# Order of loads, value products and squares at the start of an encoder layer on eight cores

## The diff under test

The value products ahead of the first key product go from three to five, and the first of them stands directly behind its tile's transposes. In GpSimd's queue the tiles 1 to 5 come ahead of the keys' weights kA, tile 6 moves from the sync engine's queue to that one, behind kA, and kvB comes last. The row of ones that spreads the norm's gains is written by VectorE. ScalarE squares the keys before it copies the values of the second attention out of PSUM. `FRONT` is shifted accordingly.

```diff
-    NXP = 6
+    NXP = 7
@@
-    LEAD = 3
-    FRONT = {e: e + LEAD for e in range(13)}
-    FRONT.update({14: 16, 16: 17, 18: 18, 19: 19})
+    LEAD = 5
+    FRONT = {e: e + LEAD for e in range(10)}
+    FRONT.update({11: 15, 13: 16, 15: 17, 17: 18, 19: 19})
@@ pe_program
-        PE.wait_ge(s_setp, 4)
+        PE.wait_ge(s_scale, 1)
...
         x_turn(0)
-        for e in range(LEAD):
-            x_turn(e + 1)
+        v_group(0)
+        x_turn(1)
+        for e in range(1, LEAD):
+            if e > 1:
+                x_turn(e + 1)
             v_group(e)
+            if e == 1:
+                x_turn(2)
         for e in range(NE):
             if e in FRONT:
@@ dve_program, normalize(m)
+            if width(m) == 640:
+                DVE.wait_ge(s_vb, m)
@@
+        DVE.memset(onesrow[:], 1.0).then_inc(s_scale, 1)
         DVE.wait_ge(s_setp, 2)
@@ act_program, square(m)
-            if width(m) == 640:
-                ACT.activation(out=VB[:, m - 1, :, 0:64], ...).then_inc(s_vb, 1)
             if m >= 2:
                 ACT.wait_ge(s_red, m - 1)
             ACT.activation(out=sq[m % 2][:, 0:nh, 0:64], ..., func=AF.Square).then_inc(s_sq, 1)
+            if width(m) == 640:
+                ACT.activation(out=VB[:, m - 1, :, 0:64], ...).then_inc(s_vb, 1)
@@ pool_program
         load_x(0)
         load_w("vA", 0, 2)
+        load_x(1)
         load_w("vA", 1, 2)
-        POOL.memset(onesrow[:], 1.0)
...
-        load_x(1)
-        load_x(2)
-        load_w("kA")
+        for e in range(2, 4):
+            load_x(e)
...
         x_rstd(0)
-        load_x(3)
-        load_w("kvB")
-        x_rstd(1)
         load_x(4)
         load_x(5)
+        x_rstd(1)
+        load_w("kA")
+        load_x(6)
+        load_w("kvB")
         x_rstd(2)
@@ sp_program
-        x_load(6)
         x_load(7)
```

More of the change, by code:

```diff
@@ L486, in values_B @@
                 PE.wait_ge(s_vb, 18)
-                PE.wait_ge(s_scale, 3)
+                PE.wait_ge(s_scale, 4)
             else:
@@ L669, in h_scale @@
             if e == 0:
-                DVE.wait_ge(s_scale, 1)
+                DVE.wait_ge(s_scale, 2)
             DVE.scalar_tensor_tensor(out=hb[e % 4][:], in0=xt[e % 8][:], scalar=rsx[:, e:e + 1], in1=gvec[:],
@@ L898, in square @@
                 ACT.wait_ge(s_ones, 2)
-            if width(m) == 640:
-                ACT.activation(out=VB[:, m - 1, :, 0:64],
-                               in_=bank(proj_bank(m) + 1)[:, 128:256].rearrange("p (h d) -> p h d", d=64),
-                               func=AF.Copy).then_inc(s_vb, 1)
             if m >= 2:
@@ L907, in square @@
                            func=AF.Square).then_inc(s_sq, 1)
+            if width(m) == 640:
+                ACT.activation(out=VB[:, m - 1, :, 0:64],
+                               in_=bank(proj_bank(m) + 1)[:, 128:256].rearrange("p (h d) -> p h d", d=64),
+                               func=AF.Copy).then_inc(s_vb, 1)
         def turned(m):
@@ L912, in turned @@
             if m == 0:
-                ACT.wait_ge(s_scale, 2)
+                ACT.wait_ge(s_scale, 3)
             ins = ACT.activation(out=KAv[:, :, m // 2, :, m % 2, :],
```

## What the kernel has to compute

```
h  = RMSNorm(x)                                   # x: (2, 8192, 1024) float32
q_A, k_A, v_A, q_B, k_B, v_B, gate_A, gate_B = split(h @ W_in)
A  = neighbourhood_attention(norm(q_A), norm(k_A), v_A)      # 8 heads of 64
Bm = sliding_window_attention(norm(q_B), norm(k_B), v_B)     # 8 heads, 2 kv heads
y  = sigmoid(gate_A) * (A @ W_a) + sigmoid(gate_B) * (Bm @ W_b)
x  = x + y @ W_out
x  = x + SwiGLU(RMSNorm(x))                       # hidden width 2816
```

## Baseline

| | before |
|---|---|
| time, median of 3 runs | 973.79 us (lowest 971.8) |
| profiled execution, its own time | 974.33 us |
| its span on the slowest core (core 6) | 973.3 us (other cores from 962.8) |
| TensorE matmul busy | 936.5 us, 96% |
| VectorE, ScalarE, GpSimd busy | 392.6, 332.3, 254.6 us |
| chain that ended last | TensorE 84%, DMA 10% |

### One profiled run, no edit

One profiled execution on the slowest core, in us unless ns is written; L12 is line 12 of the kernel. 1 busy time (PEld: TensorE's weight loads), 2 busy tenths in 40 slices (PEclk: granted clock), 3 DMA queues, 4 the chain that ended last, 5 costly groups with the idle time before them and its releaser, 6 DMA issues.

```text
span 973.3 us, 16466 instructions; the slowest of 8 cores (962.8 to 973.3 us)
## 1 busy us (share of the span) xinstructions
PE 936.5 (96%) x5686; PEld 447.9 (46%) x5686; DVE 392.6 (40%) x601; ACT 332.3 (34%) x540; POOL 254.6 (26%) x310
## 2 busy tenths in 40 slices
PE   3799999999999999999899999999999999999998
PEld 1356554444554545444344444444444444444443
DVE  2366548656555555786653221111111111111111
ACT  1466546367777787022232210011100111011100
POOL 3277658834222232654431500000000000000000
PEclk9799999999999999999999999999999999999999
DMA  8678556478745953687779891200022000310012
GB/s 179 193 167 166 94 108 105 78 147 182 155 92 113 216 129 109 149 203 199 222 211 212 178 164 45 110 20 1 1 87 87 1 1 1 115 59 0 1 44 86
DMA packets 62978, 107.78 MB, mean 111 GB/s; under 512 B 21937, under 2 KB 37809, under 8 KB 62514
## 3 DMA queue, kind: packets, MB, share of 16 engines
q1 hardware_dynamic: 50658, 70.41, 24.0%
q0 software_dynamic: 12240, 36.31, 23.2%
HBM read 107.84 MB, written 27.83 MB: 139 GB/s over the span
## 4 chain that ended last, share of the span: by engine, by line
PE 84%; DMA 10%; DVE 2%; POOL 2%; issue 1%; ACT 1%; SPq 1%; DVEq 0%; POOLq 0%; ACTq 0%
PE ps L572 31%; PE ps L661 16%; PE ps L339 13%; PE ps L462 11%; DMA out<-xt 4%; DMA xt<-xe 3%; PE ps L542 3%; PE ps L414 2%; PE ps L479 2%; PE ps L438 1%; DMA gl<-gts 1%; POOL rstd L1088 1%; PE ps L495 1%; PE ps L526 1%; PE ps L518 1%
## 5 line engine op out<-in xcount | busy, mean ns | idle before, releaser
L572 PE MATMUL ps<-hT,WGU 128*128 128x512 bf16 x1408 | 306.0, 379 | 0.0
L572 PEld LDWEIGHTS ps<-hT,WGU 128*128 128x128 bf16 x1408 | 137.5, 98 | 165.2
L995 ACT ACTIVATE sgb<-ps 128x512 f32<-128x512 f32 x88 | 52.5, 597 | 359.6 <-PE ps L572 359.6
L799 DVE TENSOR_TENSOR uT<-ps,sgb 128x512 bf16<-128x512 f32 x88 | 60.9, 692 | 248.4 <-ACT sgb L995 248.4
L661 PE MATMUL ps<-WD,uT 128*128 128x512 bf16 x704 | 152.6, 379 | 0.0
L462 PE MATMUL ps<-hT,wgr 128*128 128x512 bf16 x512 | 133.0, 382 | 0.4 <-DVE qq L698 0.4
L661 PEld LDWEIGHTS ps<-WD,uT 128*128 128x128 bf16 x704 | 69.0, 98 | 83.0
L1088 POOL TENSOR_TENSOR rstd<-ssq,mhalf 128x10 f32<-128x10 f32 (+2 forms) x36 | 96.1, 2670 | 38.8 <-DVE ssq L685 38.8
L1103 POOL TENSOR_SCALAR sg<-th 128x512 bf16<-128x512 f32 x64 | 41.4, 650 | 134.4 <-ACT th L944 89.6
L871 DVE TENSOR_TENSOR x2t<-ps,x2t 128x1024 f32<-128x1024 f32 x16 | 19.6, 1225 | 131.4 <-PE ps L661 131.4
L462 PEld LDWEIGHTS ps<-hT,wgr 128*128 128x128 bf16 x512 | 39.5, 97 | 51.8 <-issue 19.3
(11 more groups left out here) (104 smaller groups left out, 942.5 us busy)
## 6 DMA issues: line engine op xcount, KB each, us to landing
xt<-xe SPq DMA_DIRECT2D x30, 512.0 KB, 5.8
WGU<-w_gu POOLq DMA_DIRECT2D x22, 512.0 KB, 9.2
gts<-sg SPq DMA_DIRECT2D x64, 128.0 KB, 3.9
gl<-gts SPq DMA_DIRECT2D x32, 256.0 KB, 5.8
out<-xt SPq DMA_DIRECT2D x16, 512.0 KB, 7.0
x2t<-out SPq DMA_DIRECT2D x16, 512.0 KB, 3.2
out<-x2t SPq DMA_DIRECT2D x16, 512.0 KB, 2.7
WD<-w_dn POOLq DMA_DIRECT2D x22, 256.0 KB, 19.6
```

Source lines behind the costliest of these rows:

```text
L572: ins = PE.matmul(bank(2 * s + half), lhsT=WGU[j][:, half, c, :], rhs=hT[:, c, u * 512:(u + 1) * 512], start=(c == 0), stop=(c == 7))
L799: DVE.tensor_tensor(out=uT[j][:], in0=bank(2 * s + 1), in1=sgb[s][:], op=ALU.mult).then_inc(s_u, 1)
L995: ACT.activation(out=sgb[s][:], in_=bank(2 * s), func=AF.Silu).then_inc(s_silu, 1)
```

## Timing with the edit

The edit hardly moved the run time (-0.41%).

The changed kernel took 967.80 us in the median of 8 runs (965.9 to 971.16), the kernel before 971.98 in 8 runs beside them: a ratio of 0.9959, 95% interval 0.9939 to 0.9979. That is 4.2 us or 0.4% less, between 2.0 and 5.9 us by the interval. A few executions of most kernels fell into a slower state (here one of the kernel before, 1139.7 us); they count in the medians, but not in ratios, intervals and means of spans. The profiled execution took 971.16 us by its own time, with a span of 970.1 us on its slowest core, which is core 1 this time.

A forecast was written before the change was run, and what follows sets the result against it. Data arrival was taken to bound the first 45 us. Gain 4.4 - 0.8 = 3.6 us, less 1.0 us for lone key steps, net about 2.6 us: 971.2 us, range 964.5 to 976.0.

The forecast's parts named there:

- the gain passes to the end: At the start: anything gained in TensorE's waiting there passes to the end one for one.
- arrivals bind the start: First 45 us: data arrival binds, DMA engines 0.83 busy, TensorE only 23.11 us; TensorE's waiting there can be won.
- the gain comes from five value products ahead of the first key product instead of three: Start: keys' weights behind tiles 2 to 5 put five value products first; 4.4 - 0.8 = 3.6 us gained before give-backs.
- 0.8 us later: End of the first key product: tile 6's chain ends it at about 44.6 us, against 43.86 before.
- TensorE hardly waits after 45 us: From 45 us on TensorE hardly waits, so only its waiting at the start can be won.
- Tile 6 holds the first key product: Start: the first key product stands behind tile 6's transposes; tile arrives at 31.6 to 37.5 us, likeliest 34, transposes 3.83 later.
- 6.78 us from those transposes to the next: From tile 6's transposes until the first key product is through and the next transposes begin: 6.78 us, as read before.
- Two tiles' products more stand ahead of the first key product: Start: two tiles' transposes and value products more stand ahead of the first key product, 2.2 us each, 4.4 us.
- Five lone key steps: Key steps with no value product: five instead of three, 5 x 0.91 instead of 3 x 1.19, 1.0 us more.
- Squaring first takes 0.28 us out of a lone step: ScalarE's chain in a lone key step: squaring before the copy removes the 0.28 us copy from the 1.19 us wait.
- The row of ones from VectorE moves nothing: Start: ones written by VectorE gain nothing, since tile 0's arrival sets that start.
- The sync queue's tiles could push tile 6 to 40 us: Rival: sync tiles take bandwidth, first key product ends near 50.6 us, time about 977 us, 0.3% slower; chance of slower 0.02.

## Review

### Why the prediction was right, and where its terms were off

**Main cause.** The order of loads made the gain. With the keys' weights behind tiles 2 to 5, TensorE has tiles to work on while those weights arrive: its waits for scaled tiles in the first 145 us fell from 18.2 to 11.1 us in the mean of the eight cores, and the first query product, right behind the stage, starts 4.15 us earlier (135.22 to 131.07 us, mean of eight cores in one execution each). The medians lie 4.18 us apart, the spans averaged over cores and executions 4.6 us, so the gain passes to the end, as was forecast. The interval is 2.0 to 5.9 us; that two of the figures agree so closely is chance. With the old loads and lead but the small parts kept (the first value product directly behind its tile, the ones from VectorE, the keys squared first), the kernel took 974.8 us against 973.4 before (ratio 1.0014, 0.9995 to 1.0033); with the new loads and the old lead it took 966.6 (0.9925, 0.9894 to 0.9956). The first holds nothing of the gain, the second all of it. The small parts are in both, so whether the new loads need them is not shown.

**Forecast and result.** 971.2 us was forecast, 2.6 us off 973.79; measured were 967.8, 4.2 us off 971.98. That arrivals bind the start, and that TensorE's waits there can be won, was right. That the gain comes from five value products ahead of the first key product instead of three was not: with the new loads and a lead of three the first query product started at 129.3 us, earlier than with five. Terms of the sum were mis-sized as well, in opposite directions: the first key product was through 2.3 us earlier, where 0.8 us later was forecast, and the key steps without a value product cost 2.3 us more, where 1.0 was. So the time is nearer to the forecast than its terms are, and that is luck; the stated range of 964.5 to 976.0 us also holds the kernel before. That TensorE hardly waits after 45 us does not stand in the row cited, which ends there, but the page bears it out: of 36.8 us without a matmul in the whole span, 21.9 lie in the first 45.

- *Tile 6 holds the first key product; likeliest arrival 34 us, 3.83 us from there to its transposes.* The path was right: squares of tile 6 start at 31.75 to 33.48 us, 32.5 in the mean, within the 31.6 to 37.5 us stated but 1.5 us ahead of the likeliest, and the 3.83 us came out on all eight cores to 0.01 us. With tile 6 loaded ahead of the keys' weights the first key product started at 36.85 us instead of 39.07.
- *6.78 us from those transposes to the next.* This term was mis-sized. It was read on one core, the slowest, where TensorE's granted clock was 0.50 (1.2 GHz) from 36 to 40 us; the mean of the eight cores was 6.05. After the change the step took 3.9 us on five cores, whose granted clock was 1.00 (2.4 GHz) in that stretch, and 5.6 to 6.6 us on three at 0.50 to 0.70: 4.65 in the mean. With the earlier arrival, the next transposes start at 40.96 us in the mean (43.29 before), 2.3 us earlier where 0.8 us later was forecast. What decides between the two clocks on a core was not isolated: a pause of 1.86 us went with the lower one before, where the clock had fallen one tile earlier, and one of 3.00 us with the higher one after.
- *Two tiles' products more stand ahead of the first key product, so 4.4 us less behind it.* Right in size: the way from the first key product to the first query product became 1.95 us shorter, about 4.4 us less what the next term took. It is no net gain of the longer lead, though, which also put tile 6 ahead of the first key product: with the new loads and a lead of three that product started at 30.7 us.
- *Five lone key steps (without a value product beside them) cost 1.0 us more than three.* This term was mis-sized: the waits cost 2.3 us more. There were six waits, not five: four lone steps waited 1.13 to 1.41 us, the fifth 0.29, and the last key step, which has a value product but no transposes beside it, 0.29. The fifth was short because the keys' factor, which GpSimd makes by raising sums to a power, took 1.96 us there, where it took 2.81 for the first, which waited 1.14: 0.85 us is the whole difference. And a step cost more than its listed wait, since a wait is counted from the modelled end of the matmul: in one of them 2.17 us from the start of the last product to the turned keys, against 0.88 without a wait, is 1.29, where the wait listed was 1.13. Six such steps sum to 6.3 us (4 of about 1.3 to 1.6, 2 of 0.44) against three of 1.35 before.
- *Squaring first takes 0.28 us out of a lone step.* Failed in size: 0.11 us. Copy and square overlap in ScalarE; before, the square started 0.17 us behind the copy's start (99.37 and 99.54). With the copy put back first, the waits for normalized keys were 5.9 us in sum instead of 5.4, on all eight cores.
- *The row of ones from VectorE moves nothing.* Held, in sum with the other small parts: TensorE's first wait shrank from 4.4 to 2.7 us, and without the new loads nothing came of it.
- *The sync queue's tiles could push tile 6 to 40 us.* It did not happen, though the sync queue's tiles did land more slowly: 9.2 us in the median from issue to landing in the first 60 us of core 6, against 5.2 before. Once tile 6 went ahead of the keys' weights, the late tiles 8 and 9 were the next to hold TensorE (3.66 us on the slowest core), and the kernel took 968.9 us. A page of the Trainium skill, "DMA: Bandwidth & Descriptors", section "Queues, rings and completion order", says that each DMA engine goes round between the queue rows for which it has work; no run here shows the turns themselves.

What stays open: how much the lead of five costs. The stage ends at 129.3 us with a lead of three and at 131.1 with five, and the spans averaged over cores and executions are 959.1 and 962.3 us, so likely some 2 to 3 us; but the two kernels were not timed side by side, and their ratios to the one before overlap (0.9894 to 0.9956 and 0.9939 to 0.9979). No run had the lead of five with the old loads.

### What to carry to other kernels

When a stage waits for its inputs, order the loads by what can be worked on soonest, and move the weights that are needed last behind them; but a load that is brought forward delays another, so ask which arrival ends the next wait. Running further ahead with one product is not free: it can put a later arrival ahead of work whose inputs are there, and it takes filler away from the end of the stage, where steps without it waited for a chain across three other engines. And a step timed on one core may have run at TensorE's lower clock; before it goes into a sum, see the granted clock of its stretch, and the same step on the other cores.

### What the runs showed of the hardware

Tiles of one size took unlike times to land from two queues, and the times changed with what the queues held. DMA issues in the first 60 us of core 6, before and then after: tile, queue, count, size, and median us to landing.

```profile
xt<-xe SPq DMA_DIRECT2D x8, 512.0 KB, 5.2
xt<-xe POOLq DMA_DIRECT2D x6, 512.0 KB, 13.6
...
WkA<-w_ka POOLq DMA_DIRECT2D x1, 1024.0 KB, 18.1
```

```profile
xt<-xe SPq DMA_DIRECT2D x10, 512.0 KB, 9.2
xt<-xe POOLq DMA_DIRECT2D x7, 512.0 KB, 12.5
```

A time to landing counts from the issue, so in GpSimd's queue it includes the wait behind the weights; no run separates the two.

Raising 128 x 10 values to a power took GpSimd 2.81 us in some steps and 1.96 in others. Two of them, from the timeline of the kernel after, core 1:

```profile
95.70 2.81 POOL L1096 TENSOR_TENSOR rstd<-ssq,mhalf 128x10 f32<-128x10 f32 x1 [2.50 <-DVE ssq L690]
...
100.51 1.96 POOL L1096 TENSOR_TENSOR rstd<-ssq,mhalf 128x10 f32<-128x10 f32 x1 [1.03 <-DVE ssq L690]
```

During the first VectorE scaled and copied a tile (95.41 to 97.28), during the second it stood idle until 102.71. Ahead of the key steps that waited only 0.29 us it also took 1.96 us, with no tile left for VectorE to scale. No run isolated the cause.
